# Taking three parts of the tokens through all stages, with expert picks moved beside norm, retention and projection

## The chip, the cores and the metric

The kernel runs on one core of one Trainium2 chip. The metric is device time in microseconds (us). The core has TensorE (PE, matrix products; PEld its weight loads), VectorE (DVE), ScalarE (ACT), GpSimd (POOL) and SyncE (SP). SP and POOL issue most of the transfers, which 16 DMA engines carry out between DRAM and the on-chip memory.

## The reference

One inference step of one decoder layer, in float32, width 1024, for a prompt of 1024 tokens and 8 sample rows with their own retention states and cached keys and values:

```
z = rmsnorm(x);  rq,rk,rv, aq,ak,av, ga,gb = split(z @ w_in)
r_out = per-head rmsnorm(retention(rotate(rq), rotate(rk), rv))     # chunks of 128, a state carried along
a_out = rmsnorm((softmax(q1 k1) - lam * softmax(q2 k2)) @ v)        # causal, differential attention
m = sigmoid(ga) * (r_out @ w_br_ret) + sigmoid(gb) * (a_out @ w_br_att)
h = x + m @ w_out;  z2 = rmsnorm(h)
ids, gate = top 16 of 128*128 experts for each of 8 heads           # product keys, softmax
h += sum over the 128 picks of  gate * gelu(expert_u[id] . z2) * expert_v[id]
y = rmsnorm(h)
```

Outputs are y for both groups, the final retention states, and the rows of keys and values.

## The kernel before

The prompt is 8 tiles of 128 tokens; the 8 sample rows are a ninth, short tile. Three parts are named: A (tiles 0 and 1), B (tiles 2 to 4) and C (tiles 5 to 7 and the sample rows). Each stage is a function with its own scope; a new scope begins when the one before is done on every engine.

The order is: `norm_phase`, `retention_phase` and `attention_projection`, each once over all nine tiles; then for each part `attention_phase` (for C also `sample_phase`, a loop over the 8 sample rows that loads each one's state and cached key pages), `merge_phase`, `residual_phase` and `routing_phase`; then `gate_phase`, `expert_phase` and `final_phase`. The keys of all tiles (`KT`, `VA`) stay on chip. The normed columns `z` of B and C and their retention output `r` are put to DRAM and come back at the start of their attention (`late`).

The expert mixture is done in two ways. The 384 prompt tokens of C go through the dense `expert_phase`: every expert's output, times gates that `gate_phase` builds as one-hot products and stores to DRAM as `gate_scratch`, in six parts of 4 MB. The 640 tokens of A and B and the sample rows go by picks (class `Lookup`): 648 gathers, each 128 rows of 8 KB (an expert's u and v), into seven slots. Two gathers make a batch, so there are 324 batches. For each, POOL issues the gathers (L199), VectorE takes two dot products (L209), ScalarE a Gelu and two scalings by the gates (L217, L222), and VectorE adds two weighted rows to the sums (L240). The adds of a batch are queued behind the dots of the next.

Batches are written by hand into the order of each engine of a host stage: `on_dve`, `on_act` and `on_pool` put the next batches at the place where they are called, and an engine goes through its queue in order. Before, the hosts are attention B (12 batches), merge B (24), residual B (6), attention C (12), sample (20), merge C (24), residual C (8) and gate (12), 118 in all; the other 206 run in `expert_phase`. Picks can only begin once a part is routed.

In retention TensorE goes through a tile's chunk (transposes L519, scores L528, outputs L540 and L541, state L545) with the next tile's projection (L506) in between, and turns the output (L553). VectorE copies the transposed columns (L596 to L598), masks the scores (L601), takes the norm (L604 to L617) and rotates the next tile's queries and keys (L579 to L589). In projection TensorE multiplies the next tile (L726) before it transposes the one before (L735); VectorE rotates and copies (L758 to L772).

Of the kernel before, what the change touches and what calls it, by code (L numbers as in the profile page):

```python
# [11 lines left out]
ACT = mybir.ActivationFunctionType  # L12
# [3 lines left out]
P = 128  # L16
D = 1024
KD = D // P
# [25 lines left out]
NORM, RET, PROJ = range(3)  # L44
GATES, EXPERTS, FINAL = range(18, 21)
# [74 lines left out]
class Part:  # L120


    def __init__(self, index, tiles):
        self.name, self.tiles = "ABC"[index], tiles
        self.att, self.sample, self.merge, self.res, self.route = range(3 + 5 * index, 8 + 5 * index)
# [5 lines left out]
        self.z = self.q = self.r = self.a = self.m = None  # L131
# [6 lines left out]
class Lookup:  # L138
# [9 lines left out]
    def __init__(self, nc, a, mem, ctx, h_dram, z_dram, sum_dram, first):  # L148
# [17 lines left out]
        self.gathered = self.pool_at = self.dve_at = self.act_at = 0  # L166
# [95 lines left out]
    def on_pool(self, pool, count=1):  # L262

        self.pool_at = min(self.pool_at + count, self.batches)
        end = self.BATCH * (self.pool_at - 1) + self.SLOTS if self.pool_at < self.batches else len(self.steps)
        for n in range(self.gathered, min(end, len(self.steps))):
            self.gather(pool, n)
            self.gathered = n + 1
# [5 lines left out]
def build(nc, a, stop=99):  # L274
    top = ExitStack()
    with top:
# [11 lines left out]
        of_tile = [p for p in parts for _ in p.tiles]  # L288
        ident = mem.place("ident", [P, P], NORM, FINAL)
        lam = mem.place("lam", [P, 1], NORM, FINAL)  # L290
        look_scope = top.enter_context(Scope(nc))
        look = Lookup(nc, a, mem, look_scope, h_dram, z_dram, sum_dram, B.att)
        look_scope.start()

        z_C = mem.place("zT_C", [P, KD, C.width], C.att, EXPERTS)
        KT = mem.place("KT", [P, AH, SEQ], PROJ, C.att)
        VA = mem.place("VA", [P, NT, AH * ADV], PROJ, C.att)
        A.z = mem.place("zT_A", [P, KD, A.width], NORM, A.route)
        A.r = mem.place("rT_A", [P, KD, A.width], RET, A.merge)
        for p in reversed(parts):  # L300
            p.q = mem.place(f"qT_{p.name}", [P, AH, P * len(p.whole)], PROJ, p.att)
            p.a = mem.place(f"aT_{p.name}", [P, AH, p.width], p.att, p.merge)
            p.m = mem.place(f"mT_{p.name}", [P, KD, p.width], p.merge, p.res)
        late = {}
        for p in (C, B):
            p.z_kept, p.r_kept = dram(f"zT_scratch_{p.name}", [P, KD, p.width]), dram(f"rT_scratch_{p.name}", [P, KD, p.width])
            late[p] = [z_C if p is C else mem.place("zT_B", [P, KD, p.width], p.att, p.route),
                       mem.place(f"rT_{p.name}", [P, KD, p.width], p.att, p.merge)]
            p.z = mem.place(f"zT_first_{p.name}", [P, KD, p.width], NORM, PROJ)
        rows_s = {n: dram(f"sample_{n}", [NS, w]) for n, w in (  # L310
            ("rqk", 2 * RH * RDK), ("rv", RH * RDV), ("aqk", 2 * AH * 2 * ADQ), ("av", AH * ADV))}
        s_rqk = mem.place("s_rqk", [NS, 2 * RH * RDK], RET, PROJ)
        s_rv = mem.place("s_rv", [NS, RH * RDV], RET, PROJ)

        with Scope(nc) as ret:
            w_ret = mem.place("w_ret", [P, KD, WR], NORM, RET)
            w_ret_in = [ret.queue_sem(f"w_ret_loaded{b}") for b in range(WR // BANK)]
            ret.callback(ret.zero)
# [19 lines left out]
def norm_phase(nc, a, ps, ident, mem, of_tile, lam, w_ret, w_ret_in):  # L338

    with Scope(nc) as ctx:  # L340
        def sb(n, shape):
            return mem.place(f"mix_{n}", shape, NORM)
# [1905 lines left out]
```

## Time and profile before

| | |
|---|---|
| median of 3 runs | 4081.39 us (4072.09 to 4085.74) |
| profiled execution, its own time | 4082.75 us |
| span of its instructions | 4081.0 us |
| PE busy | 3178.8 us (78%) |
| DVE busy | 2614.9 us (64%) |
| ACT, POOL busy | 731.2 us, 1243.7 us |
| DMA moved | 1044.53 MB, mean 256 GB/s |

The profile is of one execution, in us from its start. A row of the timeline gives start, duration, engine, line (L506 is line 506), operation, output and inputs, their shapes and a count; in brackets stands how long the engine was idle before it and what ended that. A row of the windows view gives a stretch, its length, the busy time and number of instructions of each engine, then the granted TensorE clock as a share of full speed, the busy share of the DMA engines and what they moved. The stages lie at: norm 3 to 50, retention 56 to 378, projection 386 to 594, attention A from 598, attention B 921 to 1044, sample 1623 to 1870, gate 2351 to 2557, expert 2557 to 4043.

### The profile page before, as it was taken

To read this page: it belongs to the slowest core of one execution; us is meant where nothing else is said; L and a number is where in the kernel's file an instruction comes from. 1 tells how busy PE (TensorE), PEld (TensorE's weight loads), DVE (VectorE), ACT (ScalarE), POOL (GpSimd) and SP (SyncE) were. 2 spreads that over 40 slices of the span, in tenths; PEclk is the share of its full clock that TensorE was granted. 3 is DMA by queue.
4 is the path that set the end of the run, shared out by engine and by line. 5 is a ranking of instruction groups with operands and counts; after the bars stand their busy time and mean duration, and the time that the engine had idled before them with its cause. 6 is when DMAs were issued, how large, how long until landed. Compare 5 with 4: busy or idle time off the path is not lost. (4 is left out here: it accounts for less than half of the span.)

```text
span 4081.0 us, 33096 instructions
## 1 busy us (share of the span) xinstructions
PE 3178.8 (78%) x10192; PEld 1855.6 (45%) x10192; DVE 2614.9 (64%) x5466; ACT 731.2 (18%) x1774; POOL 1243.7 (30%) x1030
## 2 busy tenths in 40 slices
PE   6997988767775856447867354899999999999994
PEld 3553436453442524113524254455555555555552
DVE  2221112088773888644846997678887888778876
ACT  1110011015221134011221054111111111111111
POOL 0000000033342322322422375334444444444442
PEclk9998998885797956669978677899999999999997
DMA  4002103327896234977963069999999999999996
GB/s 137 6 16 88 48 17 116 139 60 279 323 377 247 63 114 178 344 277 265 401 242 108 1 205 282 363 408 392 415 410 408 407 415 410 410 406 405 406 401 250
DMA packets 316820, 1044.53 MB, mean 256 GB/s; under 512 B 125523, under 2 KB 158435, under 8 KB 229603
## 3 DMA queue, kind: packets, MB, share of 16 engines
q0 software_dynamic: 95728, 687.91, 42.1%
q1 hardware_dynamic: 215522, 346.08, 23.9%
q10 hardware_dynamic: 5392, 8.42, 0.6%
q8 instruction: 82, 1.34, 0.1%
q14 instruction: 96, 0.78, 0.1%
HBM read 988.04 MB, written 54.29 MB: 255 GB/s over the span
## 5 line engine op out<-in xcount | busy, mean ns | idle before, releaser
L199 POOL DMA_INDIRECT lk_rows<-in_expert_uv,lk_ids x640 | 964.7, 1507 | 1590.6 <-DVE lk_sums L240 1492.2
L209 DVE SCALAR_TENSOR_TENSOR lk_rows<-lk_rows,lk_z_rows 128x1024 f32<-128x1024 f32 x648 | 784.9, 1228 | 252.8 <-DMA lk_rows<-in_expert_uv,lk_ids 237.4
L240 DVE SCALAR_TENSOR_TENSOR lk_sums<-lk_rows,lk_weights,lk_sums 128x1024 f32<-128x1024 f32 x647 | 829.8, 1283 | 37.9 <-DVE lk_sums L240 0.9
L2013 PE MATMUL ps<-zT_C,ex_u 128*128 128x384 f32 x2048 | 692.6, 500 | 88.4 <-DVE ex_a L2052 50.3
L2026 PE MATMUL ps<-ex_a,ex_v 128*128 128x384 f32 x2048 | 687.2, 496 | 60.2 <-DVE accT L2061 47.6
L2013 PEld LDWEIGHTS ps<-zT_C,ex_u 128*128 128x128 f32 x2048 | 400.1, 196 | 375.6 <-issue 79.0
L2026 PEld LDWEIGHTS ps<-ex_a,ex_v 128*128 128x128 f32 x2048 | 394.8, 194 | 347.5 <-DVE accT L2061 60.6
L217 ACT ACTIVATE lk_weights<-lk_weights 128x2 f32<-128x2 f32 x324 | 66.1, 204 | 1690.9 <-DVE lk_rows L209 1690.7
L1606 POOL MEMSET rtA_scores<- 128x128 f32 x2 | 0.4, 206 | 746.6 <-POOLq L86 746.6
L2061 DVE TENSOR_TENSOR accT<-accT,ps 128x384 f32<-128x384 f32 x248 | 126.4, 547 | 77.6 <-PE ps L2026 77.6
L1919 PE MATMUL ps<-ga_onehot_i,ga_onehot_j 128*128 128x128 f32 x768 | 105.1, 301 | 73.6 <-issue 63.2
L222 ACT ACTIVATE lk_weights<-lk_weights,lk_gates 128x1 f32<-128x1 f32 x640 | 153.5, 286 | 10.6
L1919 PEld LDWEIGHTS ps<-ga_onehot_i,ga_onehot_j 128*128 128x128 f32 x768 | 100.8, 215 | 78.1 <-issue 67.2
L1167 PE MATMUL ps<-sa_key_pages,sa_att_q_padded 128*64 128x512 f32 x64 | 45.6, 878 | 89.4 <-DMA sa_key_pages<-in_cache_kT 89.4
L1653 PE MATMUL ps<-zT_C,rtC_wq 128*128 128x392 f32 x256 | 91.4, 516 | 27.9 <-DMA rtC_wq<-in_w_query 27.9
L506 PE MATMUL ps<-w_ret,zT_first_C 128*128 128x512 f32 (+1 forms) x256 | 111.5, 592 | 0.0
L1653 PE MATMUL ps<-zT_B,rtB_wq 128*128 128x384 f32 x256 | 86.9, 498 | 26.4 <-DMA rtB_wq<-in_w_query 26.4
L1930 ACT ACTIVATE ga_stage<-ps 128x1024 f32<-128x1024 f32 x48 | 92.0, 1993 | 69.4 <-PE ps L1919 69.3
L854 PE MATMUL ps<-KT,qT_C 64*128 64x512 f32 (+2 forms) x96 | 61.6, 829 | 52.7 <-PEq L86 50.1
L1884 POOL TENSOR_TENSOR ga_onehot_i<-ga_onehot_i,gT 128x1024 f32<-128x1024 f32 x48 | 90.6, 1898 | 20.3 <-DVE ga_onehot_i L1897 20.2
L1353 PE MATMUL ps<-zT_B,mgB_w 128*128 128x384 f32 x256 | 86.3, 497 | 13.4 <-DMA mgB_w<-in_w_merge 13.4
L1353 PE MATMUL ps<-zT_C,mgC_w 128*128 128x392 f32 x256 | 87.1, 499 | 12.1 <-DMA mgC_w<-in_w_merge 12.1
(483 smaller groups left out, 3885.7 us busy)
## 6 DMA issues: line engine op xcount, KB each, us to landing
ex_u<-in_expert_uT SPq DMA_DIRECT2D x128, 512.0 KB, 14.8
ex_v<-in_expert_v SPq DMA_DIRECT2D x128, 512.0 KB, 12.1
gate_scratch<-ga_stage SPq DMA_DIRECT2D x6, 4096.0 KB, 29.5
ex_gates<-gate_scratch SPq DMA_DIRECT2D x128, 192.0 KB, 8.4
mgA_w<-in_w_merge SPq DMA_DIRECT2D x8, 1792.0 KB, 7.2
mgB_w<-in_w_merge SPq DMA_DIRECT2D x8, 1792.0 KB, 9.0
mgC_w<-in_w_merge SPq DMA_DIRECT2D x8, 1792.0 KB, 12.2
lk_rows<-in_expert_uv,lk_ids POOLq DMA_INDIRECT x640, 11.1
```

The lines of the kernel that those rows point to most:

```text
L199: pool.indirect_dma_start(out=self.slot[:, s, :], out_offset=None, in_=self.a["expert_uv"], in_offset=bass.IndirectOffsetOnAxis(ap=index, ...
L209: self.nc.vector.scalar_tensor_tensor(out=u, in0=u, scalar=1.0, in1=self.z[:, t % 2, :], op0=ALU.mult, op1=ALU.mult, accum_out=self.w[:, t ...
L222: last = self.nc.scalar.activation(self.w[:, t % 2, c:c + 1], self.w[:, t % 2, c:c + 1], ACT.Copy, scale=gate[:, c:c + 1])
L240: self.nc.vector.scalar_tensor_tensor(out=total, in0=v, scalar=w, in1=total, op0=ALU.mult, op1=ALU.add).then_inc(self.added, 1)
L506: last = nc.tensor.matmul(ps[0:rows, b, :], z[:, c, :], W[:, c, b * BANK:(b + 1) * BANK], start=(c == 0), stop=(c == KD - 1))
L1353: last = nc.tensor.matmul(ps[:, 4 * s + bank, 0:hi - lo], w[:, k % 2, i, :], x[:, c, lo:hi], start=(c == 0), stop=(c == cnt - 1))
L1653: last = nc.tensor.matmul(ps[:, 3 * c + b, 0:hi - lo], wq[:, w, k, :], half.z[:, k, lo:hi], start=(k == 0), stop=(k == KD - 1))
L1919: last = nc.tensor.matmul(ps[:, 2 * s + k // 4, (k % 4) * NK:(k % 4 + 1) * NK], oj[:, s, k, :], oi[:, s, k, :], start=True, stop=True)
L1930: nc.scalar.activation(stage[:, part % 2, :, local:local + GT].rearrange("p i t -> p t i"), ps[:, 2 * s:2 * s + 2, :].rearrange("p b (t i) ...
L2013: last = nc.tensor.matmul(ps[:, n % HB, 0:DENSE], U[:, n % UB, k, :], zD[:, k, :], start=(k == 0), stop=(k == KD - 1))
L2026: last = nc.tensor.matmul(ps[:, HB + m % FB, 0:DENSE], V[:, s, m * P:(m + 1) * P], A[:, s, :], start=(c == 0), stop=(c == GC - 1))
L2061: nc.vector.tensor_tensor(accT[:, m, :], accT[:, m, :], ps[:, HB + m % FB, 0:DENSE], ALU.add).then_inc(f_added, 1)
```

## The change

Each part now goes through all the stages from norm to routing before the next part starts. So norm, retention and projection run three times, each on a part's tiles alone; their weights and tables are loaded three times; the retention state is carried in `ret_state`; and each part has its own `KT_` and `VA_` tensors, to which the keys of earlier tiles come back from DRAM (`kT_dram`) and the values from the output `o_v_p`. The tensors that took `z` and `r` of B and C to DRAM and back are gone. In norm the first two blocks of retention weights are issued right behind the second tile's x. The sample rows' retention inputs go to DRAM from retention C.

Norm, retention and projection of B and C host batches: one a tile in norm (also one for the sample rows), three a tile in retention, three a tile in projection: 21 in B and 22 in C. The sample and gate stages host none. 129 batches run ahead of the expert stage, and 195 in it. An assertion states that no pick is gathered ahead of its part's routing.

```
@@ stage numbers, Part
-NORM, RET, PROJ = range(3)
...
-        self.att, self.sample, self.merge, self.res, self.route = range(3 + 5 * index, 8 + 5 * index)
+        (self.norm, self.ret, self.proj, self.att, self.sample, self.merge, self.res,
+         self.route) = range(8 * index, 8 * index + 8)
...
-            norm_phase(nc, a, ps, ident, mem, of_tile, lam, w_ret, w_ret_in)
-            retention_phase(nc, a, ps, ident, mem, of_tile, s_rqk, s_rv, w_ret, w_ret_in)
-        attention_projection(nc, a, ps, ident, mem, of_tile, parts[1:], KT, VA, s_rqk, s_rv, rows_s)
         for p in parts:
             lookup = look if p is not A else None
-            attention_phase(nc, a, ps, ident, mem, p, late.get(p), KT, VA, lam, lookup)
+            with Scope(nc) as ret:
+                w_ret = mem.place(f"w_ret_{p.name}", [P, KD, WR], p.norm, p.ret)
+                w_ret_in = [ret.queue_sem(f"w_ret_loaded{p.name}{b}") for b in range(WR // BANK)]
+                ret.callback(ret.zero)
+                norm_phase(nc, a, ps, ident, mem, p, lam, w_ret, w_ret_in, lookup)
+                retention_phase(nc, a, ps, ident, mem, p, state, rows_s, w_ret, w_ret_in, lookup)
+            attention_projection(nc, a, ps, ident, mem, p, kT_dram, rows_s, lookup)
+            attention_phase(nc, a, ps, ident, mem, p, lam, lookup)
             if p is C:
-                sample_phase(nc, a, ps, ident, mem, p, rows_s, lam, look)
+                sample_phase(nc, a, ps, ident, mem, p, rows_s, lam)
...
-        gate_phase(nc, a, ps, mem, picks, g_dram, look)
+        gate_phase(nc, a, ps, mem, picks, g_dram)
@@ norm_phase: SP, ACT, DVE, POOL
                 sp.dma_start(x[0:rows, u, :], a["x"][lo:lo + rows, :]).then_inc(loaded[u], 16)
+                    weights(0)
+                    weights(1)
+            for b in range(2, WR // BANK):
+                weights(b)
...
                                      accum_out=st[0:rows, u, 0:1]).then_inc(squared[u], 1)
+                if look and i:
+                    look.on_act(act)
                 act.wait_ge(mean[u], ONE + it + 1)
                 nc.scalar.activation(st[0:rows, u, 2:3], st[0:rows, u, 1:2], ACT.Sqrt).then_inc(root[u], 1)
+            if look:
+                look.on_act(act)
...
                     gain[:, :].unsqueeze(2).to_broadcast([P, KD, rows]), ALU.mult).then_inc(kept[u], 1)
+                if look:
+                    look.on_dve(dve)
...
+            if look:
+                look.on_pool(pool, len(tiles))
@@ retention_phase: SP, POOL, DVE, ACT
-            for t in range(FIRST, NT):
-                p = of_tile[t]
-                sp.wait_ge(kept, ONE + t + 1)
-                sp.dma_start(p.columns(p.r_kept, t), columns[:, t % 2, :, :]).then_inc(r_stored[t % 2], 16)
...
+            if look:
+                look.on_pool(pool, 3 * M)
...
                                         None, ALU.mult).then_inc(qk_kept, 1)
+                if look:
+                    look.on_dve(dve)
                 dve.wait_ge(s_ready, ONE + t + 1)
...
                                         maskT[:, :, :], ALU.mult).then_inc(s_kept, 1)
+                if look:
+                    look.on_dve(dve)
...
                                         ALU.mult).then_inc(normed, 1)
+                if look:
+                    look.on_dve(dve)
...
             def chunk(t):
+                if look:
+                    look.on_act(act, 2)
                 act.wait_ge(out_ready, ONE + t + 1)
...
                                      ACT.Copy).then_inc(kept, 1)
+                if look:
+                    look.on_act(act)
@@ attention_projection: SP, POOL, DVE, ACT (HOSTED = 3)
+            if T0:
+                sp.dma_start(KT[:, :, 0:LO], kT_dram[:, :, 0:LO]).then_inc(earlier, 16)
+                sp.dma_start(VA[:, 0:T0, :], a["o_v_p"][0:LO, :].rearrange("(t p) n -> p t n", p=P)).then_inc(earlier, 16)
...
+            else:
+                sp.wait_ge(kept, ONE + M)
+                sp.dma_start(kT_dram[:, :, LO:HI], KT[:, :, LO:HI]).then_inc(kept_back, 16)
+                sp.wait_ge(kept_back, ONE + 16)
...
+            if look:
+                look.on_pool(pool, HOSTED * M)
...
                                       ps[:, 7, :].rearrange("p (h l) -> p h l", h=AH)).then_inc(kept, 1)
+                if look:
+                    look.on_dve(dve, HOSTED)
...
-                keep(t, t % 2, P, qk[:, :, :], VA[:, t, :])
+                keep(t, t % 2, P, qk[:, :, :], VA[:, T0 + t, :])
+                if look and t:
+                    look.on_act(act, HOSTED)
...
+            if look:
+                look.on_act(act, HOSTED)
@@ attention_phase
-            if late:
-                half.z, half.r = late
-                sp.dma_start(half.z[:, :, :], half.z_kept).then_inc(s_late, 16)
-                sp.dma_start(half.r[:, :, 0:P * M], half.r_kept[:, :, 0:P * M]).then_inc(s_late, 16)
-                sp.wait_ge(s_late, ONE + 32)
@@ sample_phase: POOL, ACT, DVE (TAIL = 4)
-            look.on_pool(pool, 2 * NS + TAIL)
...
             for b in range(NS):
-                look.on_act(act, 2)
...
             for b in range(NS):
-                look.on_dve(dve, 2)
...
-            look.on_dve(dve, 1)
...
-            look.on_dve(dve, TAIL - 1)
```

In `gate_phase` the calls that put two batches behind each of the six parts are taken out likewise.

## Rows read from the trace of the kernel before

**Rows 1.** Stage windows: PE, PEld, DVE, ACT, POOL busy, PEclk, DMA share, GB/s

```profile
56.00:378.00 322.00, 315.51 (x960) 162.90 (x960) 85.07 (x150) 34.76 (x90) 0.95 (x1) 0.99 0.07 22
...
338.00:344.00 6.00, 5.22 (x13) 3.94 (x13) 0.69 (x1) 0.00 (x0) 0.00 (x0) 0.50 0.05 15
...
386.00:594.00 208.00, 195.12 (x496) 84.69 (x496) 21.94 (x70) 11.67 (x18) 0.00 (x0) 0.97 0.19 67
1623.00:1870.00 247.00, 119.16 (x347) 46.54 (x347) 119.44 (x190) 23.05 (x72) 71.98 (x46) 0.71 0.75 279
2351.00:2557.00 206.00, 105.07 (x768) 100.77 (x768) 171.86 (x169) 100.45 (x85) 131.78 (x73) 0.75 0.85 245
2557.00:4043.00 1486.00, 1369.85 (x4096) 794.92 (x4096) 1177.84 (x1621) 188.87 (x746) 609.55 (x425) 0.96 0.99 399
```

**Rows 2.** Timeline of VectorE in merge B, two batches

```profile
1049.32 1.23 DVE L209 SCALAR_TENSOR_TENSOR lk_rows<-lk_rows,lk_z_rows 128x1024 f32<-128x1024 f32 x1 [5.50 <-PEq L86]
...
1054.22 1.22 DVE L209 SCALAR_TENSOR_TENSOR lk_rows<-lk_rows,lk_z_rows 128x1024 f32<-128x1024 f32 x1
```

**Rows 3.** Timeline of VectorE in norm, two tiles

```profile
12.78 1.23 DVE L403 TENSOR_TENSOR zT_A<-ps,mix_gain 128x1024 f32<-128x1024 f32 x1 [2.20 <-PE ps L426]
...
17.34 1.23 DVE L403 TENSOR_TENSOR zT_A<-ps,mix_gain 128x1024 f32<-128x1024 f32 x1 [2.06 <-PE ps L426]
```

**Rows 4.** Timeline of all engines, end of norm

```profile
46.27 1.28 ACT L383 ACT_TABLE_LOAD   x1
...
49.10 0.20 ACT L383 ACTIVATE mix_lam_parts<-mix_lam_parts 128x2 f32<-128x2 f32 x1 [1.54 <-DVE mix_lam_parts L408]
...
57.51 1.22 PE L506 MATMUL ps<-w_ret,zT_A 128*128 128x512 f32 x1 [9.23 <-POOL ret_state L493]
```

**Rows 5.** Timeline of attention B, its start and first dot

```profile
921.64 1.65 PE L854 MATMUL ps<-KT,qT_B 64*128 64x384 f32 x4 [38.41 <-PEq L86]
...
937.76 1.23 DVE L209 SCALAR_TENSOR_TENSOR lk_rows<-lk_rows,lk_z_rows 128x1024 f32<-128x1024 f32 x1 [5.47 <-DMA lk_rows<-in_expert_uv,lk_ids]
```

**Rows 6.** Timeline of TensorE in retention, early and last tiles

```profile
86.87 1.04 PE L519 MATMUL ps<-ident,ret_rotated 128*128 128x128 f32 x8
...
122.16 1.04 PE L519 MATMUL ps<-ident,ret_rotated 128*128 128x128 f32 x8
...
333.89 1.04 PE L519 MATMUL ps<-ident,ret_rotated 128*128 128x128 f32 x8
...
347.12 27.63 PE L506 MATMUL ps<-w_ret,zT_first_C 128*8 128x512 f32 x64
374.69 1.09 PE L553 MATMUL ps<-ident,ret_normed 128*128 128x128 f32 x8
```

**Rows 7.** Timeline of TensorE in projection, and attention A's first matmul

```profile
394.60 3.78 PE L726 MATMUL ps<-ap_w,zT_A 128*128 128x512 f32 x4 [18.82 <-DMA ap_w<-in_w_att]
...
438.10 1.04 PE L735 MATMUL ps<-ident,ap_qk 128*128 128x128 f32 x8
...
459.57 1.04 PE L735 MATMUL ps<-ident,ap_qk 128*128 128x128 f32 x8
...
598.80 0.80 PE L854 MATMUL ps<-KT,qT_A 64*128 64x128 f32 x4 [9.08 <-PEq L86]
```

**Rows 8.** Timeline of TensorE in sample, key products

```profile
1634.61 5.36 PE L1167 MATMUL ps<-sa_key_pages,sa_att_q_padded 128*64 128x512 f32 x8 [1.08 <-DMA sa_key_pages<-in_cache_kT]
...
1770.22 5.82 PE L1167 MATMUL ps<-sa_key_pages,sa_att_q_padded 128*64 128x512 f32 x8 [14.16 <-DMA sa_key_pages<-in_cache_kT]
...
1786.99 5.96 PE L1167 MATMUL ps<-sa_key_pages,sa_att_q_padded 128*64 128x512 f32 x8 [7.19 <-DMA sa_key_pages<-in_cache_kT]
```

**Rows 9.** Timeline of SyncE in gate, and the page's DMA issues

```profile
2375.11 150.71 SPq L1940 DMA_DIRECT2D gate_scratch<-ga_stage  x6
...
gate_scratch<-ga_stage SPq DMA_DIRECT2D x6, 4096.0 KB, 29.5
```

**Rows 10.** Waits of VectorE in the expert stage

```profile
DVE lk_rows L209 <- DMA lk_rows<-in_expert_uv,lk_ids: 187.6, 138, 4.2
```

More of the change, by code:

```diff
@@ L287, in build @@
         A, B, C = parts = [Part(0, TILES[:FIRST]), Part(1, TILES[FIRST:LT]), Part(2, TILES[LT:])]
-        of_tile = [p for p in parts for _ in p.tiles]
-        ident = mem.place("ident", [P, P], NORM, FINAL)
-        lam = mem.place("lam", [P, 1], NORM, FINAL)
+        ident = mem.place("ident", [P, P], A.norm, FINAL)
+        lam = mem.place("lam", [P, 1], A.norm, FINAL)
+        state = mem.place("ret_state", [P, RH, RDV], A.ret, C.ret)
         look_scope = top.enter_context(Scope(nc))
-        look = Lookup(nc, a, mem, look_scope, h_dram, z_dram, sum_dram, B.att)
+        look = Lookup(nc, a, mem, look_scope, h_dram, z_dram, sum_dram, B.norm)
@@ new lines, in build @@
+        rows_s = {n: dram(f"sample_{n}", [NS, w]) for n, w in (
+            ("rqk", 2 * RH * RDK), ("rv", RH * RDV), ("aqk", 2 * AH * 2 * ADQ), ("av", AH * ADV))}
+        for p in reversed(parts):
+            p.z = mem.place(f"zT_{p.name}", [P, KD, p.width], p.norm, EXPERTS if p is C else p.route)
+        for p in parts:
+            p.r = mem.place(f"rT_{p.name}", [P, KD, p.width], p.ret, p.merge)
+            p.KT = mem.place(f"KT_{p.name}", [P, AH, p.end * P], p.proj, p.att)
+            p.VA = mem.place(f"VA_{p.name}", [P, p.end, AH * ADV], p.proj, p.att)
+            p.q = mem.place(f"qT_{p.name}", [P, AH, P * len(p.whole)], p.proj, p.att)
@@ L354, in norm_phase @@
             "columns_kept"))
+        tiles = [(i, i % 2, i // 2, *half.tiles[i]) for i in range(len(half.tiles))]
         block = ctx.block()
@@ L359, in _, with weights @@
         def _(sp):
-            for t, lo, rows in TILES:
-                u, it = t % 2, t // 2
+            def weights(b):
+                cols = slice(b * BANK, (b + 1) * BANK)
+                sp.dma_start(w_ret[:, :, cols], a["w_ret"][:, :, cols]).then_inc(w_ret_in[b], 16)
+            for i, u, it, t, lo, rows in tiles:
                 if it:
@@ L387, in _ @@
             link = Chain(dve, s_step)
-            for t, lo, rows in TILES:
-                u, it = t % 2, t // 2
+            for i, u, it, t, lo, rows in tiles:
                 dve.wait_ge(squared[u], ONE + it + 1)
@@ L419, in _ @@
             pe.wait_ge(s_const, ONE + n)
-            for t, lo, rows in TILES:
-                u, it = t % 2, t // 2
+            for i, u, it, t, lo, rows in tiles:
                 pe.wait_ge(scaled[u], ONE + it + 1)
@@ L463, in retention_phase @@
         turned, kept, stored = sem("out_turned"), sem("out_kept"), sem("stored")
-        columns = sb("columns", [P, 2, KD, P])
-        r_stored = [sem(f"columns_stored{u}") for u in range(2)]
-        ACT_V, PROJ = 3, WR // BANK
         SCALE = float(RDK) ** -0.5
@@ L497, in project @@
             def project(t, banks, rows=P):
-                z = of_tile[t].columns(of_tile[t].z, t, rows)
+                z = half.columns(half.z, T0 + t, rows)
                 if t:
@@ L716, in _ @@
+            if T0:
+                sp.wait_ge(earlier, ONE + 32)
+            sp.wait_ge(k_stored, ONE + 16 * len(half.tiles))
+            sp.wait_ge(v_stored, ONE + 16 * len(half.tiles))
+        @block.gpsimd
+        def _(pool):
+            if look:
+                look.on_pool(pool, HOSTED * M)
         @block.tensor
@@ L718, in project @@
             def project(t, rows=P):
-                u, z = t % 2, of_tile[t].columns(of_tile[t].z, t, rows)
+                u, z = t % 2, half.columns(half.z, T0 + t, rows)
                 if t >= 2:
@@ L742, in _ @@
             turn(0)
-            for t in range(2, NT):
+            for t in range(2, M):
                 project(t)
                 turn(t - 1)
-            project(NT, NS)
-            turn(NT - 1)
+            if HAS_ROWS:
+                project(M, NS)
+            turn(M - 1)
         @block.vector
@@ L766, in _ @@
             dve.wait_ge(s_tab, ONE + 32)
-            for t in range(NT):
+            for t in range(M):
                 u = t % 2
```

228 lines of the change are left out of this document (108 added, 120 removed).

## The prediction

> **What bounds the kernel now.** I read the stage windows first, then single operations inside the stages that the change touches, then the waits. The stage windows [rows 1] show that no one engine sets the time. Retention keeps TensorE busy 315.5 of 322 us while VectorE works 85 and the DMA engines stand at 0.07; projection is alike (195 of 208, VectorE 22). The sample stage has TensorE busy half the time and the DMA engines at 0.75; the gate stage has VectorE at 172 of 206 us and DMA at 0.85; the expert stage has DMA at 0.99 (399 GB/s) beside TensorE at 1370 of 1486 us. So pick work (gathers for the DMA engines, four passes a batch for VectorE) costs most where DMA is full, and two long stages ahead of it have both engines free. The reader is to see in [rows 1] where a batch is dear and where room is.
>
> **A batch's price.** On VectorE two batches follow at 4.90 us [rows 2]. On the DMA engines one is two gathers of 128 rows of 8 KB, 2.10 MB: at the expert stage's 399 GB/s, 5.3 us [rows 1]. Before, 118 of 324 batches ran ahead of the expert stage; after, 129. Moved: 43 new ones (7 in norm, 18 in retention, 18 in projection) against 20 fewer in sample, 12 in gate, 11 in expert. All 43 at some 5 us are worth about 215 us if the new places are free; the question is what three passes through the front cost.
>
> **Norm, +70.** A tile takes 4.56 us from one copy of its columns to the next [rows 3]. From the last tile's part to the first retention matmul TensorE idles 9.2 us [rows 4]. Before, that matmul starts at 57.5. A: second copy ends at 18.6, plus 9.2, is 28 us (the weights now load behind the second x, so I take them as there in time). B: its first gathers start with the stage; in attention B, where they start before, the first dot runs 16.1 us after the first matmul [rows 5]; then three batches (14.7) alternate with two more tiles (9.1), plus 9.2: 49, and I take 50. C: four batches 19.6, three tiles and the rows 16, 9.2, and some 4 for weights beside gathers: 49. Together 127, less 57.5: +70. Low end: picks wholly under loads, 28+23+25 gives +19 and the first landing is still paid, so +52. High end: B asks for 8.4 MB of weights, 1.5 MB of x and 13 gathers of 1.05 MB, 23.5 MB, 59 us at 399 GB/s; with both parts so, +90.
>
> **Retention, +38, and projection, +116.** A retention tile takes 35.3 us between its transposes; the first transposes come 29.4 us after the first matmul; the last ones to the last output transposes take 41.9 us with the rows' projection in between [rows 6]. That projection is 27.6 us of it, and without it the squares, the scaling and the transposes would still take about 19 us. A: 29.4+35.3+19 = 84. B: two tiles more spacing, 29.4+70.6+19+6 = 125, the 6 for picks in the last tile, where nothing covers them. C: 29.4+70.6+41.9+5 = 147. Sum 356 against 318: +38. In the steady tiles I cost nine batches at nothing: VectorE's own work is 85/9 = 9.5 us a tile [rows 1], three batches add 14.7, and TensorE's 35.3 cover 24.2. The cover is thinnest after the third batch, where the next tile's rotation ends, by my count, 0.7 us ahead of its transposes; a batch 2 us longer shows as 1.3 a tile. Were none covered, 18 batches cost 88: that is the high end, +115; low, without the 11 in the last tiles, +27.
>
> After retention TensorE waits 18.8 us until the first block of projection weights is in [rows 6, 7]. Tiles follow at 21.47 us, and attention A begins 598.8-375.8 = 223 us after retention's last matmul [rows 6, 7]. Taken apart: 18.8, eight tiles 171.8, the rows' projection 20.7, a tail of 11.7. After: A 18.8+42.9+16 = 78 (the K^T store lengthens the tail). B 18.8+64.4+18, and the batches: those after the first tile's copies lie under the third projection, the three after the second tile and the three after the third have none behind them, 6 x 4.9 = 29.4: 131. C: the rows' projection covers three of those; 18.8+64.4+20.7+14.7+11.7 = 130. Sum 339 less 223: +116. Ends: stores and loads overlapping better +90; the reloads of earlier K^T and V and slow gathers +140.
>
> **Smaller terms.** Attention B no longer waits for its first gathers, 5.5 us [rows 5]: -6. After a short idle stretch the granted clock stands at 0.50, TensorE's lower level of 1.2 GHz, for 6 us [rows 1]: 3 us of work lost. Retention and projection start four times more, each after idleness: +12 (0 to 25).
>
> A rule speaks against the new places. Between Square and Sqrt of a norm tile ScalarE now runs a Gelu. The trace shows a table load of 1.28 us that begins at once and ends before the operation's data come [rows 4], so I put loads at nothing, in the waits for dots. The Trainium skill ("ScalarE: Activation LUTs", section "Table sets: the hidden batching unit") says to batch activations by set, at about 2.7 us a switch; by that, an estimate for 7 norm batches with two switches each is 38 us more. The trace's load is half as long.
>
> **Sample, -59.** Eight key loads gate the loop: from the first row's matmuls to the eighth's are 152.4 us, 21.8 a row; the last pair, behind which few gathers are left, takes 16.8, with 7.2 of it still a wait for keys [rows 8]. I take 15.0: 7 x 6.8 = 48. The tail has four batches (19.6 on VectorE), of which I count 11, since value pages are awaited as well. Ends: pitch 16.8 and 10 of the tail, 45; every batch at 4.9, 98.
>
> **Gate, -60.** Six stores of 4 MB are issued 30.1 us apart and land in 29.5 [rows 9]. VectorE alone needs (172-12x4.9)/6 = 18.8 us a part. The store alone: 0.85 x 206 = 175 us of DMA time, less 12 batches at 5.2, leaves 113, again 18.8 each. With 19.5 to 20: 6 x 10 = -60 (40 to 68).
>
> **Expert, -54.** 11 batches at 5.3 are 58; VectorE waits 188 us for gathers there [rows 10], so the stage pays for them; some is lost to TensorE's floor, 1370 of 1486. Taken: 54 (40 to 58).
>
> **The sum.** +70+38+116-6+12 = +230; -59-60-54 = -173; net +57. The profiled execution took 4082.75 us (span 4081.0), 1.4 above the median of 4081.39. 4082.75+57-1.4 is 4138; I round to 4135, since the largest term, projection, has more room below than above.
>
> **Rivals.**
> (1) Faster: the pick work taken out of sample, gate and expert gives back its full price, 98+68+58 = 224, because DMA is what those stages wait for, while projection and norm cost their low ends: 52+38+90-6+12 = 186. Net -38, 4043. It decides where the front's +230 falls under what comes back less 12. For it: DMA at 0.75 to 0.99 [rows 1]. Against: sample's loop keeps its own loads, and its last pair still takes 16.8. Chance 0.20.
> (2) Nothing measurable: gains of some 205 against a front of the same, within 0.3% (12 us, what this kernel's measurement can tell from no change): 4081. Chance 0.12.
> (3) Picks in retention are not hidden: the rotation slips past the transposes, and gathers beside weights stretch norm, front +275 and more, 4185 (range to 4230). For it: the 0.7 us of slack. Against: DMA at 0.07 there. Chance 0.10.
> (4) The stores stay at 29.5 us without gathers, so gate gives 5 in place of 60: 4190. For it: their landing equals their spacing. Against: the DMA share accounts for 18.8. Chance 0.06.
> (5) Table loads by their measured 1.28: two for each of 25 batches in norm and retention, all exposed, 64 more: 4199. Against: they begin ahead of their data. By the page named above twice that, as an estimate. Chance 0.05.
>
> **How the numbers follow.** My forecast (slower, 4095 to 4175) has 0.47 and the rivals 0.53. Slower in all: 0.47+0.10+0.06+0.05 = 0.68; same 0.12; faster 0.20. Leaving out the outer half of rival 1 and the top of 3 to 5 gives 4050 to 4200.
>
> **What would show it.** Right: retention tiles in B and C still at 35.3 us, six batches end to end on VectorE after B's last projection, gate stores 20 us apart, sample near 188 us, expert near 1432. Wrong: retention tiles above 36, sample below 160, expert falling by more than 60, or a norm stage of B above 60 us.

## The result and the profile after

The changed kernel takes 4128.01 us (median of 4 runs, 4125.20 to 4131.06) against 4077.09 for the kernel before on the same occasions (4 runs, 4072.09 to 4085.74). The ratio is 1.0123, with a 95% interval of 1.0101 to 1.0145: slower, by 1.2%. The profiled execution has a span of 4129.2 us, 48.2 more than the one before.

The terms of the prediction against the two traces (norm to the first retention matmul, retention to its last output transposes, projection on to the first matmul of attention; the others from a stage's first transfer issue to the next stage's):

| term | predicted | measured |
|---|---|---|
| norm | +70 | 25.1+71.7+57.7-57.5 = +97 |
| retention | +38 | 83.2+122.2+145.0-318.3 = +32 |
| projection | +116 | 69.1+138.9+133.2-223.0 = +118 |
| attention B and C | -6 | -4.8-1.4 = -6 |
| TensorE's clock | +12 | nothing beyond what the lines above hold |
| sample | -59 | 187.1-250.2 = -63 |
| gate (with routing C) | -60 | 341.8-403.7 = -62 |
| expert | -54 | 1414.9-1490.9 = -76 |
| merge, residual, routing, A's later stages | 0 | +8 |
| net | +57 | +48 |

Windows of the changed kernel, for norm B, sample, gate and expert (columns as in [rows 1]):

```profile
501.00:572.00 71.00, 5.88 (x24) 4.71 (x24) 18.81 (x28) 13.69 (x24) 14.08 (x13) 0.50 0.83 318
...
1869.00:2056.00 187.00, 123.56 (x347) 48.87 (x347) 23.91 (x70) 4.25 (x8) 4.60 (x3) 0.73 0.43 136
2536.00:2682.00 146.00, 98.24 (x768) 92.75 (x768) 109.53 (x97) 90.13 (x49) 91.13 (x49) 0.86 0.79 173
2682.00:4094.00 1412.00, 1341.66 (x4096) 782.09 (x4096) 1127.26 (x1556) 182.38 (x714) 572.49 (x400) 0.98 1.00 402
```

Sample and gate lie less on the DMA engines than before [rows 1] (0.43 for 0.75, 0.79 for 0.85). In the expert stage TensorE's 4096 matmuls take 1342 us for 1370, at a granted clock of 0.98 for 0.96: with fewer batches the same matmuls are themselves shorter. Norm B, 71 us long, has TensorE busy for 6 of them and the DMA engines at 0.83.

Timeline of TensorE in retention B, the first transposes of each tile and the last tile's output:

```profile
601.82 1.04 PE L531 MATMUL ps<-ident,retB_rotated 128*128 128x128 f32 x8
...
637.11 1.04 PE L531 MATMUL ps<-ident,retB_rotated 128*128 128x128 f32 x8
...
672.40 1.04 PE L531 MATMUL ps<-ident,retB_rotated 128*128 128x128 f32 x8
...
692.94 1.97 PE L565 MATMUL ps<-ident,retB_normed 128*128 128x128 f32 x8 [4.52 <-DVE retB_normed L635]
```

The tiles follow at 35.29 us, as in [rows 6], with three batches in each; those of C do the same. So the six batches that lie in each part's two steady intervals cost nothing.

Timelines of projection B, first TensorE, then VectorE (the first pass of each group of three batches, and the last dot):

```profile
719.78 42.89 PE L768 MATMUL ps<-apB_w,zT_B 128*128 128x512 f32 x96 [24.87 <-DMA apB_w<-in_w_att]
762.50 1.04 PE L777 MATMUL ps<-ident,apB_qk 128*128 128x128 f32 x8
...
783.98 1.04 PE L777 MATMUL ps<-ident,apB_qk 128*128 128x128 f32 x8
802.38 1.97 PE L777 MATMUL ps<-ident,apB_qk 128*128 128x128 f32 x8 [17.37 <-DVE apB_qk L807]
833.79 1.65 PE L903 MATMUL ps<-KT_B,qT_B 64*128 64x384 f32 x4 [29.43 <-PEq L85]
```

```profile
786.26 1.21 DVE L210 SCALAR_TENSOR_TENSOR lk_rows<-lk_rows,lk_z_rows 128x1024 f32<-128x1024 f32 x1
...
805.60 1.22 DVE L210 SCALAR_TENSOR_TENSOR lk_rows<-lk_rows,lk_z_rows 128x1024 f32<-128x1024 f32 x1
...
816.91 1.23 DVE L210 SCALAR_TENSOR_TENSOR lk_rows<-lk_rows,lk_z_rows 128x1024 f32<-128x1024 f32 x1 [0.31 <-DMA lk_rows<-in_expert_uv,lk_ids]
```

Against [rows 7] the third transposes have 17.4 us of idleness in front, ended by VectorE, and the first matmul of attention B 29.4. What VectorE did in these is in the second fence: three batches from 786.26 and, after copies, three from 805.60, their last dot at 816.91. Those are the six batches with nothing behind them.

VectorE's last adds there end at 820.7, and attention B still begins 13 us later. What runs in between is on POOL: a DRAIN, with which that engine closes the stage. The source view of the scope lines of retention B (L447) and projection B (L698) gives its duration in ns (least, median, most), then its first and last start:

```profile
L447 POOLq DRAIN  x1: 9465/9465/9465, 697.8 to 697.8; - x1
```

```profile
L698 POOLq DRAIN  x1: 9914/9914/9914, 820.8 to 820.8; - x1
```

It begins at the stage's last gathers. Each of the six front stages that host batches has one, 8.8 to 10.9 us long; in five of them the next stage begins 3 to 4 us behind it, and only in retention C the rows' projection runs past it. So projection B's first matmul comes 24.9 us after retention's last one (first line above) and not 18.8; without batches in retention it is 13.9. The prediction has no term for this DRAIN.

Timeline of TensorE in sample, first and eighth key product; then SyncE in gate and the DMA issue on the page; then VectorE's wait for gathers in the expert stage:

```profile
1880.00 5.23 PE L1211 MATMUL ps<-sa_key_pages,sa_att_q_padded 128*64 128x512 f32 x8 [1.21 <-DMA sa_key_pages<-in_cache_kT]
...
1976.88 6.27 PE L1211 MATMUL ps<-sa_key_pages,sa_att_q_padded 128*64 128x512 f32 x8 [5.99 <-DMA sa_key_pages<-in_cache_kT]
```

```profile
2560.47 96.84 SPq L1974 DMA_DIRECT2D gate_scratch<-ga_stage  x6
```

```profile
gate_scratch<-ga_stage SPq DMA_DIRECT2D x6, 4096.0 KB, 23.1
```

```profile
DVE lk_rows L210 <- DMA lk_rows<-in_expert_uv,lk_ids: 158.5, 129, 3.4
```

The key loop takes 96.9 us for seven rows, 13.8 a row, for 21.8 in [rows 8]. The gate stores are issued (96.84-0.4)/5 = 19.3 us apart for 30.1 [rows 9] and land in 23.1 for 29.5. The expert stage's wait for gathers falls from 188 [rows 10] to 158.

The one stage that came out far from its step is norm B. SyncE and ScalarE there:

```profile
501.03 0.80 SPq L365 DMA_DIRECT2D mixB_x<-in_x  x2
...
502.35 1.38 SPq L360 DMA_DIRECT2D w_ret_B<-in_w_ret  x2
508.17 18.93 SPq L365 DMA_DIRECT2D mixB_x<-in_x  x1
527.15 15.41 SPq L360 DMA_DIRECT2D w_ret_B<-in_w_ret  x2
```

```profile
545.91 1.06 ACT L380 ACTIVATE mixB_junk<-mixB_x 128x1024 f32<-128x1024 f32 x1 [24.09 <-DMA mixB_x<-in_x]
```

The third tile's x is issued at 508.17, behind two blocks of retention weights, and this issue alone lasts 18.93 us (0.33 us in the first experiment). The x is there at 545.9; ScalarE idled 24.1 us for it. Norm C, where the gathers' slots were full from the stage before, shows no such hole; its tiles follow at 9.58 us on VectorE, the sum of a tile's 4.56 [rows 3] and a batch's 4.90 [rows 2]:

```profile
1394.42 1.22 DVE L409 TENSOR_TENSOR zT_C<-ps,mixC_gain 128x1024 f32<-128x1024 f32 x1 [2.20 <-PE ps L437]
...
1404.00 1.23 DVE L409 TENSOR_TENSOR zT_C<-ps,mixC_gain 128x1024 f32<-128x1024 f32 x1 [2.06 <-PE ps L437]
```

### The profile page after: what moved, and what is told of

It is laid out like the page before. It is cut to its first block and busy times, and to the rows that moved or that the text cites. A ratio compares the mean times of both kernels' runs of the same rounds, so it can differ in the third digit from the quotient of the medians.

```text
span 4129.2 us, 33574 instructions
## 1 busy us (share of the span) xinstructions
PE 3157.2 (76%) x10192; PEld 1843.0 (45%) x10192; DVE 2610.3 (63%) x5466; ACT 760.5 (18%) x1798; POOL 1240.3 (30%) x1030
## 5 line engine op out<-in xcount | busy, mean ns | idle before, releaser
L2060 PE MATMUL ps<-ex_a,ex_v 128*128 128x384 f32 x2048 | 678.2, 491 | 46.5 <-DVE accT L2095 32.6
L2047 PE MATMUL ps<-zT_C,ex_u 128*128 128x384 f32 x2048 | 672.7, 490 | 50.1 <-DMA ex_u<-in_expert_uT 33.6
L2060 PEld LDWEIGHTS ps<-ex_a,ex_v 128*128 128x128 f32 x2048 | 390.2, 192 | 330.2 <-DVE accT L2095 48.2
L518 PE MATMUL ps<-w_ret_C,zT_C 128*128 128x512 f32 (+1 forms) x256 | 113.3, 602 | 19.8 <-PEq L85 19.8
L1955 PEld LDWEIGHTS ps<-ga_onehot_i,ga_onehot_j 128*128 128x128 f32 x768 | 92.7, 200 | 30.1 <-issue 15.2
L518 PE MATMUL ps<-w_ret_B,zT_B 128*128 128x512 f32 x192 | 85.2, 602 | 19.1 <-PEq L85 19.1
L2086 DVE TENSOR_TENSOR ex_a<-ps,ex_gates 128x384 f32<-128x384 f32 x128 | 70.5, 551 | 44.1 <-ACT ps L2075 44.1
L768 PE MATMUL ps<-apC_w,zT_C 128*128 128x512 f32 (+1 forms) x192 | 84.8, 604 | 15.8 <-DMA apC_w<-in_w_att 15.8
## 6 DMA issues: line engine op xcount, KB each, us to landing
gate_scratch<-ga_stage SPq DMA_DIRECT2D x6, 4096.0 KB, 23.1
lk_rows<-in_expert_uv,lk_ids POOLq DMA_INDIRECT x640, 10.9
```

The lines of the kernel that those rows point to most:

```text
L518: last = nc.tensor.matmul(ps[0:rows, b, :], z[:, c, :], W[:, c, b * BANK:(b + 1) * BANK], start=(c == 0), stop=(c == KD - 1))
L1955: last = nc.tensor.matmul(ps[:, 2 * s + k // 4, (k % 4) * NK:(k % 4 + 1) * NK], oj[:, s, k, :], oi[:, s, k, :], start=True, stop=True)
L2047: last = nc.tensor.matmul(ps[:, n % HB, 0:DENSE], U[:, n % UB, k, :], zD[:, k, :], start=(k == 0), stop=(k == KD - 1))
L2060: last = nc.tensor.matmul(ps[:, HB + m % FB, 0:DENSE], V[:, s, m * P:(m + 1) * P], A[:, s, :], start=(c == 0), stop=(c == GC - 1))
```

## The experiments

Twelve kernels were run, each against the kernel before on the same chip (its medians there lay between 4078.5 and 4080.7). Stage lengths are from a stage's first transfer issue to the next's. "After" is the changed kernel, 4128.0.

**x first.** In norm the weight loads go behind all x:

```diff
-                    weights(0)
-                    weights(1)
-            for b in range(2, WR // BANK):
+            for b in range(WR // BANK):
                 weights(b)
```

> Norm issues all of a part's x before any block of retention weights. First theory: in norm B the third x stood behind two weight blocks on SyncE's queue (its issue took 18.9 us, and ScalarE then idled 24 us for it); with x first that wait goes, norm B falls from 71.7 to about 50 us, norm C from 57.7 by up to 5, and the whole from 4128 to 4103 to 4110. Rival: the gathers on the same DMA engines hold x back, whatever the order on SyncE's queue; then norm B stays above 65 us and the whole within 6 us of 4128.

Measured: 4112.7 us, ratio 1.0081 (1.0065 to 1.0098). Norm B 52.3 us for 71.6, norm C 58.1 for 57.6, nothing else moved by over 4. SyncE in norm B:

```profile
508.08 0.33 SPq L365 DMA_DIRECT2D mixB_x<-in_x  x1
508.45 37.85 SPq L360 DMA_DIRECT2D w_ret_B<-in_w_ret  x4
```

The third x is issued in 0.33 us, and ScalarE no longer waits for it; the weights' issues now take 37.85 us in its place, and retention B still begins earlier. The order on SyncE's queue is part of the cause. My 4103 to 4110 was a little low; norm B came where it was expected, norm C gained nothing.

**No batches in norm.** The order of x and weights is that of the changed kernel; the 7 batches go to the expert stage.

```diff
-                norm_phase(nc, a, ps, ident, mem, p, lam, w_ret, w_ret_in, lookup)
+                norm_phase(nc, a, ps, ident, mem, p, lam, w_ret, w_ret_in, None)
```

> Norm of B and C hosts no batches; its 7 go to the expert stage, which then has 202. First theory (weight blocks ahead of x): the third x of B is still late, B falls from 71.7 only to about 55, C from 57.7 to about 35; the expert stage takes 37 to 48 us more (5.3 to 6.9 a batch); the whole is between 5 us faster and 10 slower. Rival (gathers hold x): B falls below 38 and the whole gets 10 to 25 us faster.

Measured: 4109.9 us, 1.0074 (1.0057 to 1.0091). Norm B 30.2, norm C 34.0, the expert stage 1462.4 (+47.5). SyncE in norm B:

```profile
507.73 2.08 SPq L365 DMA_DIRECT2D mixB_x<-in_x  x1
509.85 7.71 SPq L360 DMA_DIRECT2D w_ret_B<-in_w_ret  x2
```

The third x is behind the same two weight blocks and issued in 2.08 us. So the order alone doesn't hold its issue back; my 55 us for norm B was wrong, and the rival's marks (B below 38, the whole 10 to 25 us faster) are met. ScalarE in norm B:

```profile
520.91 1.06 ACT L380 ACTIVATE mixB_junk<-mixB_x 128x1024 f32<-128x1024 f32 x1 [9.49 <-DMA mixB_x<-in_x]
```

The x is still late, by 9.5 us of ScalarE's time for 24.1. Together with the first run: x first removes the wait, and taking the gathers away shortens it. Weights ahead of x hold it up by themselves, and by more when gathers run beside them; there the order costs norm B 19 us.

**Sample hosts its 20 batches again** (`sample_phase` as before the change; 175 left for the expert stage).

```diff
-                sample_phase(nc, a, ps, ident, mem, p, rows_s, lam)
+                sample_phase(nc, a, ps, ident, mem, p, rows_s, lam, look)
```

> The sample stage hosts its 20 batches again, as before the change; the expert stage has 175 left. First theory: the expert stage is near TensorE's floor (busy 1342 of 1412 us), so it gives back 25 to 50 us of the 63 that sample takes more: slower by 13 to 38, 4141 to 4166. Rival: a batch in the expert stage is worth the 6.9 us that the change saved there for each (76 us for 11): 138 back for 63, faster by some 75, 4053.

Measured: 4138.6 us, 1.0142 (1.0126 to 1.0159), 2 us below my range; the rival is out. Sample 253.3 for 187.1, expert 1360.5 for 1414.9. Window of the expert stage and VectorE's longest wait in it:

```profile
2752.00:4112.00 1360.00, 1328.99 (x4096) 779.18 (x4096) 1026.63 (x1436) 169.06 (x654) 525.69 (x360) 0.99 0.96 387
```

```profile
DVE accT L2103 <- PE ps L2068: 224.3, 65, 9.0
```

TensorE is busy for 1329 of 1360 us, and VectorE now waits for TensorE, 224 us, more than for gathers. The last 20 batches off this stage give 2.7 us each: TensorE is the bound below some 182 batches.

**No batches in projection** (213 for the expert stage).

```diff
-            attention_projection(nc, a, ps, ident, mem, p, kT_dram, rows_s, lookup)
+            attention_projection(nc, a, ps, ident, mem, p, kT_dram, rows_s, None)
```

> Projection of B and C hosts no batches; its 18 go to the expert stage, which then has 213. First theory: nine of them stood with nothing behind them (about 44 us and some 5 to 10 of slower exit), and the expert stage pays 95 (bytes, 5.3 a batch) to 124 (6.9) for 18: slower by 40 to 75, 4168 to 4203. Rival: exposed batches cost as much in projection as in the expert stage, so hosting there is worth nothing: within 12 us of 4128.

Measured: 4165.2 us, 1.0213 (1.0196 to 1.0230). Projection B 86.8 for 122.3, C 104.8 for 125.6: 56 us for 18 batches. The expert stage takes 94.8 more, 5.3 for each. Hosting pays, but the nine without cover are paid for in full: the three between B's last two transposes cost 14.7, and the three behind the last tile 21 in either part (from its last transposes to attention's first matmul 29.4 and 30.1 us, now 8.4 and 9.0), their passes and POOL's DRAIN together. The whole came 3 us under my range.

**Three passes alone.** No batches in norm, retention and projection, sample and gate as before the change.

```diff
-                norm_phase(nc, a, ps, ident, mem, p, lam, w_ret, w_ret_in, lookup)
-                retention_phase(nc, a, ps, ident, mem, p, state, rows_s, w_ret, w_ret_in, lookup)
-            attention_projection(nc, a, ps, ident, mem, p, kT_dram, rows_s, lookup)
+                norm_phase(nc, a, ps, ident, mem, p, lam, w_ret, w_ret_in, None)
+                retention_phase(nc, a, ps, ident, mem, p, state, rows_s, w_ret, w_ret_in, None)
+            attention_projection(nc, a, ps, ident, mem, p, kT_dram, rows_s, None)
...
-                sample_phase(nc, a, ps, ident, mem, p, rows_s, lam)
+                sample_phase(nc, a, ps, ident, mem, p, rows_s, lam, look)
...
-        gate_phase(nc, a, ps, mem, picks, g_dram)
+        gate_phase(nc, a, ps, mem, picks, g_dram, look)
```

> Three passes through norm, retention and projection, but the picks where they were before the change (none in these, 20 in sample, 12 in gate, 206 batches in the expert stage). First theory: the passes alone cost about 125 us (norm 21+30+34 for 53, retention 89+131+147 for 330, projection 64+87+105 for 213, and 5 to 6 back in attention B and C): 4195 to 4210, with an expert stage of about 1473, on the line between 195 and 213 batches. Rival: the passes themselves cost little and the picks in them make most of the 247 us: below 4150. Second question: the expert stage took 1491 with the same 206 batches before the change; if 206 batches cost that by themselves, it is 1485 to 1495 here.

Measured: 4182.8 us, 1.0252 (1.0235 to 1.0270). The front costs, against before, norm +32, retention +26, projection +42, attention B and C -9: 91 us, less than my 125, so the whole lies 12 us under my range. The expert stage takes 1485.8 with 206 batches, as it did before the change (1490.9):

```profile
2667.00:4152.00 1485.00, 1366.17 (x4096) 793.65 (x4096) 1180.37 (x1622) 188.87 (x746) 606.85 (x425) 0.96 0.99 399
```

So the changed kernel's batch places are worth 4182.8-4128.0 = 55 us, and the three passes cost more than that: 102 against the kernel before.

**The old order with sample and gate bare** (238 for the expert stage): the kernel before with `sample_phase` and `gate_phase` of the changed one.

```diff
-                sample_phase(nc, a, ps, ident, mem, p, rows_s, lam, look)
+                sample_phase(nc, a, ps, ident, mem, p, rows_s, lam)
...
-        gate_phase(nc, a, ps, mem, picks, g_dram, look)
+        gate_phase(nc, a, ps, mem, picks, g_dram)
```

> The order of before the change, but sample and gate host no batches; the expert stage has 238. First theory: sample and gate give 63 and 61 us, the expert stage takes 32 x 5.3 = 170 (bytes): slower by 30 to 60, 4108 to 4138. Rival (6.9 us a batch, as from 206 to 195): 221 more there, slower by 97, 4175.

Measured: 4106.0 us, 1.0073 (1.0050 to 1.0095). Sample 184.4 and the step to the expert stage 342.9 for 403.7, so 66 and 61 us less; the expert stage takes 1635.1, 144 more than with 206 batches, 4.5 each. The whole is 2 us under my range, far from the rival's 4175:

```profile
2435.00:4069.00 1634.00, 1420.34 (x4096) 814.65 (x4096) 1336.12 (x1814) 211.54 (x843) 697.14 (x489) 0.93 1.00 404
```

The same 4096 matmuls now take 1420 us at a granted clock of 0.93.

**No batches in retention** (213 for the expert stage).

```diff
-                retention_phase(nc, a, ps, ident, mem, p, state, rows_s, w_ret, w_ret_in, lookup)
+                retention_phase(nc, a, ps, ident, mem, p, state, rows_s, w_ret, w_ret_in, None)
```

> Retention of B and C hosts no batches; its 18 go to the expert stage, which has 213. First theory: only the batches of each part's last tile cost time in retention, so B falls from 138.8 to 127 to 133 and C from 152.6 to 147 to 150; the expert stage takes some 95 more as it did with 213; 4205 to 4217. Rival: the batches stretch retention as a whole: B and C fall by 40 or more together, and the sum is below 4190.

Measured: 4200.0 us, 1.0293 (1.0274 to 1.0311). Retention B 120.9 for 138.8, C 145.0 for 152.6: 25.5 us for 18 batches, those of the last tiles and the exit behind them. From retention's first matmul to its last output transposes B takes 115.4 for 122.2 and C 138.8 for 145.0; from there to projection's first matmul B takes 13.9 for 24.9 and C 14.5 for 15.8. POOL's DRAIN of 9.5 us at the end of retention B is gone. The expert stage takes 98.3 more. B fell by more than I had put (127 to 133), so the whole came 5 us under my range; the rival's 40 us are not there.

**Norm's batches out, sample's in** (182 for the expert stage).

```diff
-                norm_phase(nc, a, ps, ident, mem, p, lam, w_ret, w_ret_in, lookup)
+                norm_phase(nc, a, ps, ident, mem, p, lam, w_ret, w_ret_in, None)
...
-                sample_phase(nc, a, ps, ident, mem, p, rows_s, lam)
+                sample_phase(nc, a, ps, ident, mem, p, rows_s, lam, look)
```

> Norm hosts no batches, sample its 20 again; 182 in the expert stage. First theory: the expert stage falls from 1462 with 202 to about 1378 (slopes of 6.8 a batch down to 195 and 2.7 below), for 66 in sample: 18 faster than without norm's picks, 4085 to 4100. Rival: below 195 batches it stays at 1400 or more: 4110 to 4130.

Measured: 4075.8 us, ratio 0.9990 (0.9980 to 1.0001): as fast as before the change, to within what these runs can tell. Sample 251.3, expert 1361.1:

```profile
2677.00:4038.00 1361.00, 1328.91 (x4096) 778.85 (x4096) 1062.20 (x1478) 173.88 (x675) 543.46 (x374) 0.99 0.99 397
```

182 and 175 batches take the same time there: TensorE's floor. It is faster than either of my two ranges.

**Batches under cover, two runs.** The numbers in each stage stay; the places inside change. In retention three batches stand ahead of the first tile's rotation, and none in the last tile; in projection three (C) or six (B) stand ahead of the first rotation, and none after the last tile's copies. The second of the two has it on top of the run before.

```diff
 retention, VectorE (ScalarE alike)
-                if look:
+                if look and t < M - 1:
                     look.on_dve(dve)
...
+            if look:
+                look.on_dve(dve, 3)
             dve.wait_ge(s_tab, ONE + 16 * 5)
 projection
+    HOSTS = (3, 3, 3, 0) if HAS_ROWS else (6, 3, 0, 0)
...
+            if look:
+                look.on_dve(dve, HOSTS[0])
             dve.wait_ge(s_tab, ONE + 32)
...
-                    look.on_dve(dve, HOSTED)
+                    look.on_dve(dve, HOSTS[t + 1])
```

> The same number of batches in every stage as after the change, but in retention three of the nine stand ahead of the first tile's rotation (under its 29 us of products) and none in the last tile; in projection those behind the last tile's copies (in B also those behind the last but one) stand ahead of the first rotation, under the first two products. First theory: a batch costs only where TensorE has nothing to do beside it, so the stages come near their times without any batch (retention 121 and 145, projection 87 and 104): B and C fall by 17 and 7 in retention, by some 30 and 19 in projection: 4050 to 4070. Rival: a batch costs its share of DMA and ScalarE wherever it stands, and the weights of projection are late behind its gathers: less than 25 faster, 4103 or more.

> The same places in retention and projection, no batches in norm, 20 in sample, 182 in the expert stage. First theory: the gains add up, some 73 below the 4076 that it had with the batches in their old places: 3995 to 4020, faster than before the change by 1.4 to 2%. Rival: 4050 or more, as above.

Measured: 4100.4 us, 1.0050 (1.0030 to 1.0070), and 4046.4 us, 0.9916 (0.9900 to 0.9933), each between its theory and its rival, and nearer to the rival. In the first, retention B fell from 138.8 to 122.3 and C from 152.6 to 149.3, near their times without batches; projection B only from 122.3 to 117.8, C from 125.6 to 119.6. TensorE in projection B of the second:

```profile
667.12 9.29 PE L773 MATMUL ps<-apB_w,zT_B 128*128 128x512 f32 x16 [13.31 <-DMA apB_w<-in_w_att]
684.64 9.06 PE L773 MATMUL ps<-apB_w,zT_B 128*128 128x512 f32 x16 [8.24 <-DMA apB_w<-in_w_att]
708.45 29.70 PE L773 MATMUL ps<-apB_w,zT_B 128*128 128x512 f32 x64 [14.76 <-DMA apB_w<-in_w_att]
```

It waits three times for weights, 13.3, 8.2 and 14.8 us. The batches found their cover, and their gathers seem to hold up the weights' transfers instead; the next runs try that. For retention the first theory held for B (16.5 us less of 17) and half for C (3.3 of 7); part of it is the exit, since the gathers are now issued early enough for POOL's DRAIN to end before the stage does. For projection the rival's second half, late weights, is what the trace shows.

**Weights before gathers, two runs.** In projection POOL waits for the three weight blocks before it issues gathers, on top of the last run; the second of the runs has the last line as well.

```diff
             if look:
+                for b in range(3):
+                    pool.wait_ge(s_w[b], ONE + 16)
                 look.on_pool(pool, HOSTED * M)
...
-    HOSTS = (3, 3, 3, 0) if HAS_ROWS else (6, 3, 0, 0)
+    HOSTS = (3, 3, 3, 0) if HAS_ROWS else (5, 4, 0, 0)
```

> The best so far, with one wait more: in projection POOL issues gathers only once the three blocks of projection weights are in; the first three batches of the stage are in their slots already. First theory: the weights came late in the run before (TensorE idled 8 and 15 us in B, 10.5 in C for them) because the gathers filled the DMA engines; now projection goes from 118 to 100 to 110 us in B, where batches four to six ahead of the first rotation come late, and from 121 to 106 to 111 in C: 4020 to 4035. Rival: the weights come as late without the gathers, for other reasons: 4040 to 4050.

> As the run before it, with B's projection batches five ahead of the first rotation and four after the first tile in place of six and three. First theory: within 5 us of that run, B's projection 95 to 108.

Measured: 4005.1 us, 0.9820 (0.9803 to 0.9836), and 4009.8, 0.9834 (0.9816 to 0.9853). TensorE in projection B of the first:

```profile
668.27 43.86 PE L775 MATMUL ps<-apB_w,zT_B 128*128 128x512 f32 x96 [13.37 <-DMA apB_w<-in_w_att]
711.97 1.04 PE L784 MATMUL ps<-ident,apB_qk 128*128 128x128 f32 x8
```

The first wait is as before, the other two are gone; projection B takes 91.8 us and C 107.9, near their 87 and 105 without batches, and the whole is 15 us below my range. With only the order of weights and gathers changed, the gathers are shown to be what held the weights up. Where the batches stand among themselves (six and three, five and four) makes no difference that these runs show. This version is 1.8% faster than the kernel before the change, and some 3% faster than the changed one. That transfers issued from SyncE and from POOL run on the same 16 DMA engines and interleave is what the Trainium skill says ("DMA: Bandwidth & Descriptors", section "Issuing engines are not separate DMA queues"); these runs agree, at 23 us of weight waits in one projection stage.

## Why the prediction was right

The forecast was slower, 4135, by the difference of two large sums: +230 in the front against -173 behind. Measured are +241 and -201, and +8 elsewhere. Point by point:

- **Retention hides its batches in the steady tiles**: right, and shown twice. The tiles stay at 35.29 us, and taking all 18 batches out gave 25.5 us, all of it in the last tiles (6.8 and 6.2 us for the 6 and 5 that I had) and at the exits. The batches in steady tiles are twelve, not the nine of the prediction. Rival 3 is out.
- **Projection**: right in the place, two groups of three batches in B with nothing behind them; without batches it is 56 us shorter. That the sum fits (+118 for +116) is in part luck: A came to 69.1 for 78, B to 138.9 for 131, C to 133.2 for 130. The 18.8 us ahead of the first product were 13.3, 24.9 and 15.8, and the tail of B is long by POOL's DRAIN, which the sum leaves out.
- **Sample and gate**: right. The store spacing of 19.3 us rules out rival 4; the loop's pitch came to 13.8 where I had 15.0.
- **Norm**: mis-sized, +97 for +70. The step that failed is the 50 us of norm B. For A the weights are taken "as there in time", and for B their bytes are counted only for the high end; that the third x would stand behind weights which the gathers slow down is not in the step. It cost 19 us, shown by the run with x first. Norm C was 9 us over as well: VectorE's last pass ends at 1427.5 and retention's first matmul comes 14.7 us later for my 9.2, with a DRAIN of 10.6 us in between. The sign set for this, a norm stage of B above 60 us, is met.
- **The clock term**: it should have been 0. From the first product to the first transposes retention takes 29.9, 29.1 and 29.6 us in A, B and C for 29.4 before, and projection 43.1, 42.7 and 43.2 for 43.5, so the rows that I took these durations from hold the start after idleness already.
- **Expert**: mis-sized, -76 for -54, and the sign set for it, a fall by more than 60, is met. The step took a batch as its bytes, 5.3 us, less something for TensorE's floor. Over the wide stretch the bytes are right, but single stretches are not:

| batches | 175 | 182 | 195 | 202 | 206 | 213 | 238 |
|---|---|---|---|---|---|---|---|
| expert stage, us | 1360.5 | 1361.1 | 1414.9 | 1462.4 | 1485.8, 1490.9 | 1509.7, 1513.3 | 1635.1 |

From 195 to 238 it is 220.2/43 = 5.1 us a batch. From 195 to 206, which is where the change moved, it is 6.5 to 6.9; from 206 to 213 it is 2.7 to 3.9; below 182 nothing. That the 206 lie high is a matter of the number, since the three passes alone show it in another order of stages. By the windows, 206 batches move 1486 us x 399 GB/s = 593 MB and 195 move 1412 x 402 = 568: the 25 MB are some 63 us of the 76, and the rest is the lower rate. Why 206 lies high was not tried; how the batches fall on the 128 chunks is a guess.
- **Rival 1**, faster, needed the front at 186 and 224 back. Back came 201, so it wasn't far off on that side; the front came out above its price, 241. The passes alone, with no batch in them, cost 91 us, and the 43 batches another 150 there, 3.5 us each.
- **Rival 5**, table loads: in norm C the tiles follow at 9.58 us where tile and batch alone make 9.46, so loads between Square and Sqrt cost next to nothing there, while VectorE has the batch's passes to do. In norm B VectorE waited 2.2 and 3.4 us for the Sqrt of the second and third tile, for 0.3 before. By the Trainium skill's figure ("ScalarE: Activation LUTs", section "Table sets: the hidden batching unit") an estimate for norm is 38 us lost to switches; the trace doesn't agree: every load takes 1.28 us, and most lie in other waits.
- **Rival 2**, nothing measurable, is out by the interval, 1.0101 to 1.0145.

The errors in norm (+27), clock (-12) and expert (-22) offset each other, and +8 came from stages that I had at 0. That the total lies within 7 us of the forecast is luck; the places of cost and gain are those that it names, the sizes of norm and the expert stage are not.

## What to carry to other kernels

A host stage is free only where the main engine has work behind the guest and the guest's transfers have no deadline of another in front of them: price a place by both, tile by tile, the last tile and the first loads apart, and let the stage's last gather be issued well before its end. Here the same 18 batches of projection cost 56 us spread behind every tile, some 47 moved ahead of the first while gathers ran against weights, and under 9 once the gathers waited for them. A stage that many batches leave has a floor on its other engine; find it before taking more out.

## What the runs showed of the hardware

The issue of one 512 KB transfer on SyncE's queue took 18.9 us behind two 2 MB loads while gathers from POOL ran, 2.1 us behind the same loads without them, and 0.33 us ahead of them. The 4096 matmuls of the expert stage took 1329, 1342, 1366 and 1420 us of TensorE's time with 175, 195, 206 and 238 batches beside them, at granted clocks of 0.99, 0.98, 0.96 and 0.93. In norm, retention and projection of B and C POOL's DRAIN behind a stage's gathers took 8.8 to 10.9 us in the changed kernel, and 0.03 us in the runs that took a stage's gathers out. An ACT_TABLE_LOAD took 1.28 us each time.
